# Norm squares added across tiles on GpSimd, and nine of 24 modulation sums kept for PE's waits

### Which function is being tuned?

```python
def rmsnorm(x, g):                     # twice a layer, once at the end
    return x * rsqrt(mean(x * x, axis=-1) + 1e-6) * g
sh1, sc1, g1, sh2, sc2, g2 = split(silu(cond) @ w_ada + b_ada, 6)   # modulation, for c and for c_ctx
h = rmsnorm(x, norm1_g) * (1 + sc1) + sh1
branches, gates = four_mixers(h @ w_in)
x = x + g1 * (sum_n sigmoid(gates[n]) * (branches[n] @ w_branch[n])) @ w_out
h = rmsnorm(x, norm2_g) * (1 + sc2) + sh2
x = x + g2 * hier_moe(h)               # router, four groups of experts, tokens sorted by group
```

### What does the change do?

Squares: four buffers in place of two. A first norm's tiles are added on POOL in pairs (0+1, 2+3, 4+5; tiles 6 and 7 stay single), a second norm's tiles 0 to 6 all into one; PE then takes five groups, or two, where it took eight tiles. The first two groups of a first norm are taken after the fourth and the sixth product of `back`. Modulation: the sums 15 to 23 are kept in SBUF of their own instead of two buffers in turn; PE adds 15 to 19 over partitions right behind the second norm's `stats`, and 20 to 23 between the last block of experts and `back`. DVE takes the first five between two tiles of the second norm, the last four ahead of `back`.

```diff
+ADA_KEPT = (15, 20, 24)
+SQUARE_GROUPS = [((0, 1), (2, 3), (4, 5), (6,), (7,)), ((0, 1, 2, 3, 4, 5, 6), (7,))]
+SQUARE_IN = [(0, 1, 2, 3, 0, 1, 2, 3), (0, 1, 2, 1, 2, 1, 2, 3)]
+SQUARE_ADDS = [[(g[0], kt) for g in groups for kt in g[1:]] for groups in SQUARE_GROUPS]
...
-        nsq = view(scr, 0, 2, T)
+        squares = [view(scr, at, T) for at in (0, 640, 3840, 4480)]
...
+        ada_kept = [view(fm..., slot_ * T, 2, 2 * P)
+                    for slot_ in (HOG, HOG + 1, NAK, NAK + 1, SK)] + [view(odd, 4 * P * n, 2, 2 * P) for n in range(4)]
...
-            def stats(l, k):
-                for kt in range(KT):
-                    pe.wait_ge(sq_ready.sem, sq_ready.at(l, k * KT + kt + 1))
+            def stats(l, k, groups=None):
+                all_ = SQUARE_GROUPS[k]
+                for n in groups if groups is not None else range(len(all_)):
+                    g = all_[n]
+                    if len(g) > 1:
+                        pe.wait_ge(sq_added.sem, sq_added.at(l, adds_upto(k, g[-1])))
+                    else:
+                        pe.wait_ge(sq_ready.sem, sq_ready.at(l, k * KT + g[0] + 1))
                     for b, lo, hi_ in ((4, 0, LAT), (5, LAT, T)):
-                        mm = pe.matmul(ps[:, b, 0:hi_ - lo], c("ones"), nsq[:, kt % 2, lo:hi_],
+                        mm = pe.matmul(ps[:, b, 0:hi_ - lo], c("ones"), squares[SQUARE_IN[k][g[0]]][:, lo:hi_],
...
-                        for q in range(N_ADA):
+                        for q in range(ADA_KEPT[0]):
                             if summed_at(q) + 1 == at:
                                 modulation(l, q)
-                    if j.kind == "out":
...
+                    if j.kind == "back" and j.arg in (3, 5):
+                        stats(l + 1, 0, (j.arg // 2 - 1,))
...
+            def kept_modulations(l, k):
+                first_q, end_q = ADA_KEPT[k], ADA_KEPT[k + 1]
+                pe.wait_ge(sums_ready.sem, sums_ready.at(l, end_q))
+                for q in range(first_q, end_q):
+                    for a in range(2):
+                        for w in range(2):
+                            at = 4 * (q - first_q) + 2 * a + w
+                            mm = pe.matmul(ps[:, 7 - k, at:at + 1], sums_of(q)[:, w, a * P:(a + 1) * P],
+                                           c("ones")[:, 0:1], start=True, stop=True)
+                mm.then_inc(ada_full.sem, 1)
...
                 stats(l, 1)
+                pe.wait_ge(ada_out.sem, ada_out.at(l, ADA_KEPT[0]))
+                kept_modulations(l, 0)
                 router(l)
...
+                kept_modulations(l, 1)
                 run_part(l, "back")
-                stats(l + 1, 0)
+                stats(l + 1, 0, (2, 3, 4))
...
             def norm_x(l, k):
...
+                    if k == 1 and kt == 5:
+                        take_kept(l, 0)
...
+            def add_squares(l, k):
+                for n, (first_, kt) in enumerate(SQUARE_ADDS[k]):
+                    pool.wait_ge(sq_ready.sem, sq_ready.at(l, k * KT + kt + 1))
+                    if n > 0:
+                        pool.wait_ge(sq_added.sem, sq_added.at(l, adds_before(k, n)))
+                    alone(pool)
+                    acc = squares[SQUARE_IN[k][first_]]
+                    pool.tensor_tensor(acc, acc, squares[SQUARE_IN[k][kt]], ALU.add).then_inc(sq_added.sem, 1)
```

More of the change, by code:

```diff
@@ L269, in n_keys, with groups_before, adds_before, adds_upto @@
     return hi_ - lo + (P if i < LT else 0)
+SQUARE_GROUPS = [((0, 1), (2, 3), (4, 5), (6,), (7,)), ((0, 1, 2, 3, 4, 5, 6), (7,))]
+SQUARE_IN = [(0, 1, 2, 3, 0, 1, 2, 3), (0, 1, 2, 1, 2, 1, 2, 3)]
+SQUARE_ADDS = [[(g[0], kt) for g in groups for kt in g[1:]] for groups in SQUARE_GROUPS]
+def groups_before(k, n):
+    return sum(len(g) for g in SQUARE_GROUPS[:k]) + n
+def adds_before(k, n):
+    return sum(len(a) for a in SQUARE_ADDS[:k]) + n
+def adds_upto(k, kt):
+    return adds_before(k, len([a for a in SQUARE_ADDS[k] if a[1] <= kt]))
 class Counted:
@@ L315, in tell @@
         return sig.sem, 1
-OWN_STEPS = {"act": (6, 0), "dve": (602, 0)}
+OWN_STEPS = {"act": (6, 0), "dve": (603, 0)}
 def build(nc, A):
@@ L411, in build, with sums_of @@
         lbraw = view(scr, 0, DEPTH, 2 * BW)
-        mraw = view(scr, 4096, 2 * LEVELS, HD)
+        mraw = view(scr, 1920, 2 * LEVELS, HD)
         ada_sums = [view(o[:, :, :].rearrange("p a t -> p (a t)"), 4 * P * n, 2, 2 * P) for n in range(2)]
+        ada_kept = [view(fm[:, :, :].rearrange("p n t -> p (n t)"), slot_ * T, 2, 2 * P)
+                    for slot_ in (HOG, HOG + 1, NAK, NAK + 1, SK)] + [view(odd, 4 * P * n, 2, 2 * P) for n in range(4)]
+        def sums_of(q):
+            return ada_sums[q % 2] if q < ADA_KEPT[0] else ada_kept[q - ADA_KEPT[0]]
         fm_rows = fm[:, :, :].rearrange("p n t -> p (n t)")
@@ L474, in build @@
         head_sums = sem("head_sums")
-        ada_full = counted("ada_full", N_ADA, HEAD_PAIRS)
-        ada_out = counted("ada_out", N_ADA, HEAD_PAIRS)
+        ada_full = counted("ada_full", ADA_KEPT[0] + 2, HEAD_PAIRS)
+        ada_out = counted("ada_out", ADA_KEPT[0] + 2, HEAD_PAIRS)
         sq_ready = counted("sq_ready", 2 * KT)
-        sq_used = counted("sq_used", 2 * KT)
+        sq_used = counted("sq_used", sum(len(g) for g in SQUARE_GROUPS))
+        sq_added = counted("sq_added", sum(len(SQUARE_ADDS[k]) for k in range(2)))
         rs_ready = counted("rs_ready", 2)
@@ L656, in unit @@
                 return view(ring[:, pair % RING, :], (x_ % 2) * UNIT, KT, P)
-            def stats(l, k):
-                for kt in range(KT):
-                    pe.wait_ge(sq_ready.sem, sq_ready.at(l, k * KT + kt + 1))
+            def stats(l, k, groups=None):
[6 more added lines that the diff above has]
+                        pe.wait_ge(sq_ready.sem, sq_ready.at(l, k * KT + g[0] + 1))
                     for b, lo, hi_ in ((4, 0, LAT), (5, LAT, T)):
-                        mm = pe.matmul(ps[:, b, 0:hi_ - lo], c("ones"), nsq[:, kt % 2, lo:hi_],
-                                       start=(kt == 0), stop=(kt == KT - 1))
+                        mm = pe.matmul(ps[:, b, 0:hi_ - lo], c("ones"), squares[SQUARE_IN[k][g[0]]][:, lo:hi_],
+                                       start=(n == 0), stop=(n == len(all_) - 1))
                     mm.then_inc(sq_used.sem, 1)
@@ L848, in run_part @@
                         at = NB * j.arg[0] + j.arg[1]
-                        for q in range(N_ADA):
+                        for q in range(ADA_KEPT[0]):
                             if summed_at(q) + 1 == at:
                                 modulation(l, q)
-                    if j.kind == "out":
-                        for q in range(N_ADA):
-                            if summed_at(q) + 1 == NB * KT + j.arg:
-                                modulation(l, q)
+                    if j.kind == "back" and j.arg in (3, 5):
+                        stats(l + 1, 0, (j.arg // 2 - 1,))
             def modulation(l, q):
@@ L1130, in norm @@
                         act.wait_ge(*out_of(l, kt - KT))
[L1131 to L1134, removed]
+                    if k == 0 and kt >= 4:
+                        act.wait_ge(sq_used.sem, sq_used.at(l, groups_before(k, kt // 2 - 1)))
+                    if k == 1 and 3 <= kt < 7:
+                        act.wait_ge(sq_added.sem, sq_added.at(l, adds_upto(k, kt - 2)))
+                    act.activation(squares[SQUARE_IN[k][kt]], x[:, kt, :], ACT.Square).then_inc(sq_ready.sem, 1)
+                act.wait_ge(sq_used.sem, sq_used.at(l, groups_before(k + 1, 0)))
                 act.activation(rs, banks(4, 2)[:, 0:T], ACT.Ln, bias=eps[:, 0:1], scale=1.0 / D).then_inc(*own.step())
@@ L1510, in ada_op @@
                 if n % 16 == 0:
-                    dve.wait_ge(ada_full.sem, ada_full.at(l, q - 1))
+                    if q < ADA_KEPT[0]:
+                        dve.wait_ge(ada_full.sem, ada_full.at(l, q - 1))
                     dve.wait_ge(arrived[pair % RING].sem, arrived[pair % RING].at(l, 16 * (pair // RING + 1)))
@@ L1514, in ada_op @@
                 w = view(ring[:, pair % RING, :], 0, 2, KT, P)
-                acc = ada_sums[q % 2][:, w_, :].rearrange("p (u m) -> p u m", u=2)
+                acc = sums_of(q)[:, w_, :].rearrange("p (u m) -> p u m", u=2)
                 if w_ == 0:
@@ L1531, in take_modulation, with take_kept @@
                 sums_ = ps[:, 6 + q % 2, 0:4].rearrange("p (u w) -> p u w", w=2)
[L1532 to L1540, removed]
+                i = HEAD_PAIRS + q
+                b = pb("b_ada")[:, 2 * i:2 * i + 2].unsqueeze(2).to_broadcast([P, 2, 2])
+                dve.tensor_tensor(mod[:, 2 * i:2 * i + 2, :], sums_, b, ALU.add).then_inc(*own.tell(ada_out, ada_out.at(l, q + 1)))
+                if i == 19:
+                    gain(l, 1)
+            def take_kept(l, k):
+                first_q, end_q = ADA_KEPT[k], ADA_KEPT[k + 1]
+                dve.wait_ge(ada_full.sem, ada_full.at(l, ADA_KEPT[0] + k + 1))
```

(18 more changed lines are left out.)

### What does the profiler show before the change?

One profiled execution on the slowest core, in us unless ns is written; L12 is line 12 of the kernel. 1 busy time (PEld: TensorE's weight loads), 2 busy tenths in 40 slices (PEclk: granted clock), 3 DMA queues, 4 the chain that ended last, 5 costly groups with the idle time before them and its releaser, 6 DMA issues.

```text
span 2567.0 us, 35782 instructions
## 1 busy us (share of the span) xinstructions
PE 2426.9 (95%) x13902; PEld 1703.3 (66%) x13902; DVE 1079.8 (42%) x2235; ACT 408.1 (16%) x700; POOL 265.5 (10%) x415
## 2 busy tenths in 40 slices
PE   6999988999999999999789999899999998999994
PEld 5857766555555488888676766755555556888882
DVE  5657544565553221111155765545565513111112
ACT  2222243000000210000023224310000003000002
POOL 0044232000000010000002532200000001000000
PEclk8999999999999999999999999999999999999997
DMA  8310100333332168898721001123433313888882
GB/s 321 116 34 34 60 24 26 123 123 115 140 123 99 50 227 315 309 312 309 276 101 54 34 23 44 34 77 112 143 128 123 117 64 118 309 312 309 311 302 105
DMA packets 59177, 382.26 MB, mean 149 GB/s; under 512 B 7152, under 2 KB 9632, under 8 KB 18336
## 3 DMA queue, kind: packets, MB, share of 16 engines
q1 hardware_dynamic: 47376, 338.19, 37.3%
q0 software_dynamic: 7872, 30.48, 3.3%
q10 hardware_dynamic: 3792, 11.78, 1.2%
HBM read 363.10 MB, written 21.53 MB: 150 GB/s over the span
## 4 chain that ended last, share of the span: by engine, by line
PE 93%; DVE 3%; issue 2%; ACT 1%; DMA 1%; POOL 0%; DVEq 0%; ACTq 0%; POOLq 0%
PE ps L671 35%; PE ps L828 18%; PE ps L835 9%; PE ps L689 5%; PE ps L717 3%; PE ps L777 3%; PE ps L949 3%; PE ps L663 2%; PE ps L1020 2%; PE ps L863 1%; PE ps L770 1%; PE ps L694 1%; PE ps L1034 1%; PE ps L886 1%; PE ps L1003 1%
## 5 line engine op out<-in xcount | busy, mean ns | idle before, releaser
L671 PE MATMUL ps<-h_sb,ring_sb 128*128 128x512 f32 (+1 forms) x2304 | 637.9, 435 | 0.0
L671 PEld LDWEIGHTS ps<-h_sb,ring_sb 128*128 128x128 f32 x2304 | 353.3, 191 | 275.8 <-issue 275.7
L828 PEld LDWEIGHTS ps<-scr_sb,ring_sb 128*128 128x128 f32 x4096 | 467.3, 192 | 33.4 <-issue 33.4
L828 PE MATMUL ps<-scr_sb,ring_sb 128*128 128x128 f32 x4096 | 467.9, 275 | 3.3 <-ACT scr_sb L1179 3.3
L1521 DVE SCALAR_TENSOR_TENSOR o_sb<-ring_sb,cond_sb,o_sb 128x256 f32<-128x256 f32 x672 | 296.0, 482 | 11.9
L835 PE MATMUL ps<-ring_sb,scr_sb 128*128 128x512 f32 x512 | 231.9, 595 | 1.2 <-DVE scr_sb L1434 1.2
L1446 DVE SCALAR_TENSOR_TENSOR fm_sb<-ps,cs_sb,fm_sb 128x1024 f32 (+1 forms) x48 | 61.6, 1284 | 288.6 <-PE ps L835 288.6
L835 PEld LDWEIGHTS ps<-ring_sb,scr_sb 128*128 128x128 f32 x512 | 92.3, 190 | 95.6 <-issue 94.0
L1173 ACT ACTIVATE scr_sb<-ps 128x640 f32<-128x640 f32 x64 | 45.0, 703 | 682.7 <-PE ps L671 682.7
L671 PE MATMUL ps<-tmr_sb,ring_sb 128*128 128x512 f32 (+1 forms) x512 | 139.5, 434 | 2.2 <-DVE tmr_sb L1425 2.2
L1423 DVE TENSOR_TENSOR scr_sb<-ps,scr_sb 128x640 f32<-128x640 f32 x48 | 39.6, 824 | 225.3 <-PE ps L671 225.3
(11 more groups left out here) (265 smaller groups left out, 2579.9 us busy)
## 6 DMA issues: line engine op xcount, KB each, us to landing
ring_sb<-ws SPq DMA_DIRECT2D x312, 1024.0 KB, 4.9
slot_y<-fm_sb POOLq DMA_DIRECT2D x16, 512.0 KB, 6.0
tmr_sb<-slot_rows POOLq DMA_DIRECT2D x14, 512.0 KB, 4.6
lpa_sb<-lpa ACTq DMA_DIRECT2D x2, 2562.0 KB, 8.6
slot_rows<-zeros POOLq DMA_DIRECT2D x8, 512.0 KB, 8.2
tmr_sb<-wb SPq DMA_DIRECT2D x8, 512.0 KB, 5.7
scr_sb<-wb SPq DMA_DIRECT2D x8, 512.0 KB, 5.6
x_sb<-xT ACTq DMA_DIRECT2D x1, 2560.0 KB, 19.6
```

The costliest lines, as they stand in the source:

```text
L671: mm = pe.matmul(dst[:, lo:hi_], w(k), src(k, lo, hi_), start=(k == 0), stop=(k == n_k - 1))
L828: mm = pe.matmul(dst[:, ft * P:(ft + 1) * P], w[:, k, :], hb[:, k, :], start=(k == 0), stop=(k == KT - 1))
```

### What were the times without the change?

| | before |
|---|---|
| median of the timed runs | 2569.6 us |
| profiled execution, its time | 2568.61 us |
| profiled execution, its span | 2567.0 us |
| PE busy | 2426.9 us (95%) |
| DVE busy | 1079.8 us (42%) |
| ACT busy | 408.1 us (16%) |
| POOL busy | 265.5 us (10%) |
| PE's share of the chain that ended last | 93% |
| mean granted TensorE clock | 0.977 |

### What was expected?

The prediction took PE, with 93% of the chain, to set the end. Merge 14.8, second norm 11.4 and first norm 3, less 0.6 for sums before the router, gave 28.6 us gained: 2541 us, between 2533 and 2552.

### What happened to the run time?

Run time went down by 0.78%.

The changed kernel takes 2547.9 us (median of 4 runs, 2547.1 to 2549.6) where the kernel before takes 2569.4 us (median of 4, one of which took 2766.2 us and is left out of the ratio). The ratio is 0.9922, with a 95% interval of 0.991 to 0.9934: faster by 21.5 us, and less than 2%. The profiled execution spans 2545.5 us, against 2567.0 us.

What follows compares the result with a forecast made beforehand.

Steps and rivals of the forecast that it cites:

- Merge and out, 14.8 us forecast: In merge, nine modulations leave each layer at 0.82 us of PE time each, 14.8 us gained in all.
- Second norm, 5.7 us a layer gained by the shorter stats: Second norm: the last tile sets the end, at about 874.4 in place of 880.2; 5.7 us a layer, 11.4 us.
- Five sums in front of the router at 0.3 us a layer: Behind the second norm's stats, five modulations cost 4.1 us where PE idles 3.80 us; 0.3 us a layer stays.
- The other four sums of a layer: The other four modulations fall into PE's long wait for the gathered rows and cost nothing.
- First norm, 3 us forecast: First norm: three groups instead of eight follow back, but PE waits for POOL's adds; 1.5 us a layer kept, 3 us.
- Start, nothing forecast: At the kernel's start, the change gains nothing.
- The strongest way to a slower kernel: POOL's adds hold back up; PE runs router and sort at half clock, some 15 us a layer, ending near 2580 us.
- POOL's adds, feared there at some 3 us: In back, POOL's adds take about 3 us and hold it up, part of the strongest way to a slower kernel.

### Why was the prediction right, and where its terms were off?

The forecast was 2541 us, 2533 to 2552, within 2%; measured were 2547.9 us. Direction and range held. The sum was too large: 28.6 us forecast, 21.5 us measured, as two of its terms were too good. That it was not further off was luck in part: the start, which the forecast put at nothing, gave 3.1 us.

The main cause of the measured outcome is that PE (TensorE) sets the end and lost work in two places, while part of that work came back in front of the router. The places are merge (the gate and branch products, between which the one-column products of the modulation stood) and the second norm's `stats` (PE's adding of the squares over partitions). With the modulation alone the kernel took 2559.0 us against 2568.7 us, and its profile gained 12.4 us in both merges; with the squares alone it took 2561.7 us, and its profile gained 5.5 us in each second norm. With both, the two merges gave 12.5 us and the second norms 6.8 us of the 21.5 us.

- **Merge and out, 14.8 us forecast: mechanism right, 12.6 us measured.** A modulation taken out saves 0.89 us (6.25 us for seven), a little more than the 0.82 us between two starts. The forecast took nine modulations a layer out of merge. But only seven stood where they cost merge time and one inside out; one stood in a wait of PE, ahead of out, where DVE has to finish the last tile: out starts 4.19 us after the last branch product with it or without it. Sixteen of 18 counted, 14.3 us. And the wait that this one leaves, 1.86 us instead of 1.08 us, was followed in layer 0 by half clock (a granted clock of 0.50, 1.2 GHz): 1.7 us lost. With two idle products in that wait neither layer lost them; without, four profiles lost them in one layer each, so one filled profile makes the cause likely and does not prove it.
- **Second norm, 5.7 us a layer gained by the shorter stats: right.** Seven tiles' squares are added on POOL while out runs, so that two groups instead of eight tiles are left to PE. With the squares alone it measured 5.52 us in both layers. The adds on POOL of 1.54 us hide under out's products, which come 8.65 us apart.
- **Five sums in front of the router at 0.3 us a layer: the step that failed most.** The forecast priced the 20 one-column products (40 matrix instructions) at 4.1 us, by their length in merge, against a wait of 3.80 us. They took 6.7 and 4.6 us: PE falls to half clock among them although it is busy (2.00 us of 2.00 when the clock fell from 0.98 to 0.50), and the router begins at half clock behind them. With the modulation alone they cost 2.1 us a layer, with the whole change 3.8 and 0.5 us (5.52 us less 1.73 and 5.04), and 3.8 us in both layers when only the first norm was put back as it was. With all nine sums moved to the wait ahead of back the second norm gained 4.9 and 5.5 us. The other four sums of a layer, which the change puts there from the start, cost nothing, as forecast: the stretch of the experts changed by 0.1 us.
- **First norm, 3 us forecast: nothing.** Fewer tiles stand behind back, but PE waits 3.0 us in each layer for POOL's adds, and the residuals behind them come later. In layer 0 the next input product starts 0.9 us sooner behind the start of back, and then stays at half clock for longer (16.48 us instead of 15.77 us). With the first norm put back as it was, stretch and product together took as long, 36.1 us against 36.5 us.
- **Start, nothing forecast: 3.1 us in the profiled execution.** Three other runs with the same code there gained 0.9 to 1.8 us, the two with the old squares there 0.1 and 0.2 us. So 1 to 3 us belong to the squares added on POOL.
- **The strongest way to a slower kernel** named half clock through router and sort, at some 15 us a layer. The mechanism was there, the size was not: over both layers, router and what stands in front of it lost some 4 us to the five sums, and no layer's sort lost more than 1.2 us in any run. The forecast gave no row for the 15 us. POOL's adds, feared there at some 3 us, took 1.54 us.

Over the whole execution the mean granted clock fell from 0.977 to 0.973. That is 2 x (0.027 x 2545.5 - 0.023 x 2567) = 19 us more at half clock; had PE been busy in all of them, some 10 us of gain went that way, an estimate from above, since part of them fell into waits. No run of its own shows more of it than the 1.7 us of out, and that in one profile.

### What carries over to other kernels?

Work moved into a wait of the engine that sets the end is free only while the wait outlasts it: here 20 one-column products took the place of 3.80 us of waiting and cost 2 us a layer, with nothing else changed, while 36 of them cost nothing in a wait of 17 us. Before counting a removed piece as gain, look whether it stood in a wait already; the modulation ahead of out did. And price moved work in its new surroundings, not by its length in a dense stretch.

### What did the runs show of the hardware?

- PE can be busy without a gap and still be granted half clock. In the second norm of layer 0 it was busy 2.00 us of 2.00 with one-column products when the clock fell from 0.98 to 0.50, and the matrix instructions went from 0.10 to 0.18 us each. With all nine sums ahead of back it fell from 0.99 to 0.50 in the same way, and there PE had come from the expert products without a gap. The Trainium skill, "TensorE: Matmul & The Clock Gate", section "What's actually happening", says that the gate is set by how busy PE has lately been; here the busy time of the profile alone did not keep the clock up, and the measurement decides.
- The same program loses a different amount to it from layer to layer and from run to run: 6.69 and 4.56 us for the same 20 products in the two layers of one execution, 2550.1 to 2562.0 us for the squares alone, at mean granted clocks from 0.976 to 0.972. The same section of the Trainium skill says that the same kernel measures a different number of slow products from run to run, there at the kernel's start; these runs agree, and show it in the midst of a kernel.
- Idle work can keep the clock up. With eight products of 512 columns in the wait ahead of the router the clock stayed at 1.00 in both layers, where PE was at half clock in all twelve such places of the other profiles; but they took 7.0 us, and nothing was gained. Two such products in a wait of 1.86 us came with a next stage that was 1.7 us faster in layer 0; one profile shows it, and chance is not ruled out.
- An add of 128x640 float32 on POOL took 1.54 us, where 1.4 us had been estimated from wider products. The Trainium skill, "GPSIMD Engine Reference", section "Elementwise — side-by-side cycle accounting", gives 4497 ns for an add of 2048 columns; scaled to 640 that is 1.41 us, an estimate by that page, and the trace lies 9% above it.
